# One kernel, five edits: the order of Norm's small matmuls, of the last merge pair and of the pool pairs, common segment ends, and modulation rows at other places

**Profile.** The page is one execution under the profiler, slowest core; times in us unless marked ns, Lnnn a source line. Parts: engine busy times, 40 slices in busy tenths (PEclk is TensorE's granted clock), DMA queues, the critical chain, the costliest instruction groups (busy, mean ns, idle before and its releaser), DMA issues.

```text
span 2624.0 us, 49155 instructions; the slowest of 8 cores (2615.4 to 2624.0 us)
## 1 busy us (share of the span) xinstructions
PE 2442.1 (93%) x15856; PEld 1541.9 (59%) x15872; DVE 1859.9 (71%) x3716; ACT 1316.5 (50%) x2414; POOL 387.9 (15%) x533
## 2 busy tenths in 40 slices
PE   1798999899899999999999999899989999989995
PEld 0365666566556777677565666466645666655663
DVE  4588568997888667873887567976288755697636
ACT  5445234986564334973445323876173322278623
POOL 0110004002310003002200002100221000130011
PEclk9899999999899999999999999899999999999997
DMA  9487446277656455444557433164035433614402
GB/s 255 88 172 189 75 94 107 74 173 172 145 129 154 90 100 89 74 91 98 114 118 148 76 66 67 30 104 72 10 64 106 89 65 64 106 33 81 73 1 72
DMA packets 78105, 257.80 MB, mean 98 GB/s; under 512 B 7712, under 2 KB 20000, under 8 KB 77856
## 3 DMA queue, kind: packets, MB, share of 16 engines
q0 software_dynamic: 46944, 170.41, 38.3%
q1 hardware_dynamic: 30912, 84.26, 10.2%
HBM read 416.65 MB, written 8.39 MB: 162 GB/s over the span
## 4 chain that ended last, share of the span: by engine, by line
PE 76%; DVE 11%; issue 5%; DMA 3%; ACT 3%; SPq 2%; DVEq 0%; POOL 0%; ACTq 0%; POOLq 0%
PE PS L611 76%; DVE xT L578 4%; DMA rows<-wada 3%; SPq L620 2%; DVE segs L595 2%; DVE rows L578 1%; ACT segs L568 1%; ACT hT L568 1%; DVE rows L595 1%; ACT rows L694 1%; DVE big L595 1%; DVE xT L595 1%; DVE lns L578 1%; DMA rows<-wstream 1%; ACT xT L568 0%
## 5 line engine op out<-in xcount | busy, mean ns | idle before, releaser
L611 PE MATMUL PS<-hT,wsl 128*128 128x384 bf16 (+6 forms) x9264 | 1493.3, 315 | 108.3 <-ACT hT L568 71.4
L611 PEld LDWEIGHTS PS<-hT,wsl 128*128 128x128 bf16 x9264 | 901.1, 98 | 614.8 <-issue 148.9
L611 PE MATMUL PS<-big,wsl 128*128 128x384 bf16 (+4 forms) x3888 | 617.7, 313 | 0.0
L611 PEld LDWEIGHTS PS<-big,wsl 128*128 128x128 bf16 x3888 | 379.5, 98 | 201.3
L620 POOL DMA_DIRECT2D wsl<-wstream x290 | 158.6, 548 | 1581.4 <-PE PS L611 1506.6
L568 ACT ACTIVATE segs<-PS,hb 128x384 f32<-128x384 f32 (+3 forms) x288 | 158.5, 555 | 426.0 <-PE PS L611 270.1
L595 DVE SCALAR_TENSOR_TENSOR segs<-segs,vecs_s 128x384 f32<-128x384 f32 (+4 forms) x528 | 306.5, 586 | 61.2 <-ACT segs L568 38.0
L568 ACT ACTIVATE segs<-PS,vecs_s 128x384 f32<-128x384 f32 (+8 forms) x456 | 246.8, 545 | 153.7 <-PE PS L611 149.9
L595 DVE SCALAR_TENSOR_TENSOR segs<-segs,PS 128x384 f32<-128x384 f32 (+3 forms) x288 | 146.7, 520 | 230.2 <-PE PS L611 184.9
L568 ACT ACTIVATE segs<-segs,vecs_s 128x384 f32<-128x384 f32 (+4 forms) x528 | 288.0, 582 | 43.3 <-DVE segs L595 15.6
L595 DVE SCALAR_TENSOR_TENSOR big<-PS,vecs_s,segs 128x384 bf16<-128x384 f32 (+4 forms) x360 | 208.7, 581 | 61.0 <-ACT segs L568 26.4
(11 more groups left out here) (81 smaller groups left out, 1666.2 us busy)
## 6 DMA issues: line engine op xcount, KB each, us to landing
wsl<-wstream POOLq DMA_DIRECT2D x290, 512.0 KB, 6.5
rows<-wada SPq DMA_DIRECT2D x83, 512.0 KB, 6.2
rows<-wstream POOLq DMA_DIRECT2D x34, 512.0 KB, 7.8
big<-wada SPq DMA_DIRECT2D x13, 512.0 KB, 22.2
rows<-xs SPq DMA_DIRECT2D x8, 576.0 KB, 5.7
xT<-xs SPq DMA_DIRECT2D x3, 1536.0 KB, 10.4
y<-xT SPq DMA_DIRECT2D x3, 1536.0 KB, 6.0
rows<-wpool SPq DMA_DIRECT2D x8, 512.0 KB, 7.7
```

The lines of the kernel that those rows point to most:

```text
L611: R.op("pe", lambda e, oa=oa, la=la, ra=ra, st=st, sp_=sp_: e.matmul(oa, la, ra, start=st, stop=sp_), reads=(la, ra), writes=(oa,), signal ...
```

**Old kernel.**

| what | before |
|---|---|
| median of 3 runs (2625.9 to 2627.57) | 2627.49 us |
| the profiled execution: its own time, and its span on the slowest core | 2625.54 us, 2624.0 us |
| spans of the eight cores | 2615.4 to 2624.0 us |
| mean granted TensorE clock | 0.977 to 0.981 |
| TensorE busy (PE) | 2442.1 us, 93% |
| VectorE busy (DVE) | 1859.9 us, 71% |
| ScalarE busy (ACT) | 1316.5 us, 50% |
| GpSimd busy (POOL) | 387.9 us, 15% |
| chain that ended last, by engine | PE 76%, DVE 11%, issue 5%, DMA 3%, ACT 3% |

**Reference program.**

```python
def layer_norm(x, g, b):
    xf = x.astype(jnp.float32)
    mu = jnp.mean(xf, axis=-1, keepdims=True)
    var = jnp.mean(jnp.square(xf - mu), axis=-1, keepdims=True)
    y = (xf - mu) * lax.rsqrt(var + LN_EPS)
    return (y * g.astype(jnp.float32) + b.astype(jnp.float32)).astype(x.dtype)
...
    c_act = jax.nn.silu(c)
    for l in range(DEPTH):
        ada = (c_act @ w_ada[l] + b_ada[l])[:, None, :]
        sh1, sc1, gt1, sh2, sc2, gt2 = jnp.split(ada, 6, axis=-1)

        h = x * (1.0 + sc1) + sh1
        z = h @ w_in[l] + b_in[l]                       # (B, S, D_IN)
        zb, zc, zx, zu, zv, zp, zg = jnp.split(z, split_points, axis=-1)
        y_a = (zb * causal_dwconv(zc * zx, conv_a[l])) @ w_a_out[l]
        y_b = spatial_gating(jax.nn.gelu(zu), jax.nn.gelu(zv), ln_v_g[l], ln_v_b[l],
                             w_spatial[l], b_spatial[l]) @ w_b_out[l]
        y_c = multiscale_pool(zp, w_pool[l], pool_scale[l])
        g_a, g_b, g_c = jnp.split(jax.nn.sigmoid(zg), 3, axis=-1)
        merged = g_a * y_a + g_b * y_b + g_c * y_c
        x = layer_norm(ALPHA * x + gt1 * (merged @ w_o[l]), ln1_g[l], ln1_b[l])

        h = x * (1.0 + sc2) + sh2
        up_a, up_g = jnp.split(h @ w_up[l] + b_up[l], 2, axis=-1)   # (B, S, D_FF) each
        f = jax.nn.gelu(causal_dwconv(up_a, conv_ffn[l]) + conv_ffn_b[l]) * up_g
        x = layer_norm(ALPHA * x + gt2 * (f @ w_down[l]), ln2_g[l], ln2_b[l])
    return x
```

**Change tried.**

- `Plan.order`: a `loose` node that could start in the same eighth of a microsecond as another is taken first, instead of by its due time; `Plan.due` takes 0.15 us off for a step that crosses engines.
- `mixing`: the pool pairs run 3, 2, 1, 0 instead of 0, 1, 2, 3. The last pair is no longer followed by `w_o` of all segments: for each segment in turn, its two merges are recorded, then `w_o` and Norm of that segment. The scaling of x by ALPHA for the last pair moves ahead of it.
- Segment ends of the first pass (columns 126 to 1152) go from 468 and 810 to 508 and 854, and the loads of x and the first modulation of x follow; layer 1 of that pass keeps 554 and 854.
- The modulation rows leave the spatial-gating loop and go three to a merge chunk; in `ffn` there is a `tick` at every second step instead of every third. The pool weights are loaded at group 3 instead of 5.
- Weight chunks may use the row buffers from `w_o` on instead of from `w_up` on.

```diff
@@ -19,6 +19,7 @@
 ALPHA = (2 * DEPTH) ** 0.25
 EPS = 1e-5
 POOL_W = (2, 4, 8, 16)
+PAIRS = (3, 2, 1, 0)
 TT = 1152
 TOK_IN = 2 * TT
 TOK_OUT = 2048
@@ -73,7 +74,7 @@
             chunk("w_in", r * 8 + c)
     for g in range(8):
         chunk("w_in", 24 + g)
-    for jp in range(4):
+    for jp in PAIRS:
         for j in (2 * jp, 2 * jp + 1):
             chunk("w_in", 40 + j)
         for j in (2 * jp, 2 * jp + 1):
@@ -95,7 +96,7 @@
 
 PLAN = slot_plan()
 NPLAN = len(PLAN)
-FFN_AT = next(i for i, _s in enumerate(PLAN) if _s[0] == "B" and _s[1][0][0] == "w_up")
+WIDE_AT = next(i for i, _s in enumerate(PLAN) if _s[0] == "B" and _s[1][0][0] == "w_o")
 WHERE = {}
 for _i, _s in enumerate(PLAN):
     if _s[0] == "B":
@@ -375,7 +376,7 @@
                         a.due = b.due
             for n in reversed(nodes):
                 for j in n.nexts:
-                    lim = nodes[j].due - nodes[j].cost
+                    lim = nodes[j].due - nodes[j].cost - (0.0 if nodes[j].eng == n.eng else 0.15)
                     if n.due > lim:
                         n.due = lim
 
@@ -428,7 +429,7 @@
                         t = max(t, sorted(p.free[i] for i in b.places())[k])
                     if not ok or t == float("inf"):
                         continue
-                    key = (int(t * 8), n.due, i)
+                    key = (int(t * 8), -1e9 if n.loose else n.due, i)
                     if mine is None or key < mine[0]:
                         mine = (key, t, i)
                 if mine is not None and (best is None or mine[1] < best[1]):
@@ -478,6 +479,10 @@
     return [(lo, lo + step), (lo + step, lo + 2 * step), (lo + 2 * step, hi)]
 
 
+
+CUTS = {126: [(126, 508), (508, 854), (854, TT)], 254: [(254, 554), (554, 854), (854, TT)], 0: thirds(0, TT)}
+
+
 def build_program():
     nc = bass.Bass("TRN2", target_bir_lowering=False)
     es = ExitStack()
@@ -624,7 +629,7 @@
         def V(l, col, n=1):
             return vecs[:, l, col:col + n]
 
-        XB = [(0, 468), (468, 812), (812, TT)]
+        XB = [(0, 508), (508, 854), (854, TT)]
 
 
         loaded = {}
@@ -632,7 +637,7 @@
         def slot_of(l, run, i):
             key = (l, run, i)
             if key not in loaded:
-                wide = i >= FFN_AT
+                wide = i >= WIDE_AT
                 b = Buf(p_w, BF16, "w", 0, NW + NROW if wide else NW, len(p_w.queue.get("row", ())) if wide else None)
                 loaded[key] = b
                 dst = b[:, 0:SLOT]
@@ -650,7 +655,7 @@
         def row_load(src, dt=F32):
             b = Buf(p_w, dt, "row", NW)
             dst = b[:, 0:D]
-            dma("sp", dst, src, lambda b=b: "r%d" % (b.slot - NW), 128 * D * 4, writes=[dst], new=[b])
+            dma("sp", dst, src, lambda b=b: "r%d" % (b.slot - NW), 128 * D * 4, writes=[dst], new=[b], slack=4.0)
             return b
 
         def bank():
@@ -717,7 +722,7 @@
                 ada_dot(0, c, got[c])
                 stt(der[:, 0, 0, c:c + 1], ada[:, 0, 8 + c:9 + c], 1.0, V(0, V_BADA + 8 + c), ALU.add, ALU.add)
                 tt(der[:, 0, 1, c:c + 1], ada[:, 0, c:c + 1], V(0, V_BADA + c), ALU.add)
-                act(hT[:, c, 0:468], xT[:, c, 0:468], AF.Identity, bias=der[:, 0, 1, c:c + 1], scale=der[:, 0, 0, c:c + 1])
+                act(hT[:, c, 0:XB[0][1]], xT[:, c, 0:XB[0][1]], AF.Identity, bias=der[:, 0, 1, c:c + 1], scale=der[:, 0, 0, c:c + 1])
             for lo, hi in XB[1:]:
                 for c in range(8):
                     act(hT[:, c, lo:hi], xT[:, c, lo:hi], AF.Identity, bias=der[:, 0, 1, c:c + 1], scale=der[:, 0, 0, c:c + 1])
@@ -819,7 +824,7 @@
 
 
         def mixing(l, run, c0, first):
-            parts = thirds(c0, TT)
+            parts = CUTS[c0]
             at = lambda col: LEAD + col - c0
             mhi = 256
 
@@ -920,7 +925,7 @@
             if c0 >= 128:
                 stretches = [(c0, 512), (512, 768), (768, TT)]
             for g in range(8):
-                if g == 5:
+                if g == 3:
                     pool_weights()
                 for lo, hi in stretches:
                     n = hi - lo
@@ -951,10 +956,9 @@
                             bsb.view(lambda b, nb=nb, g=g: b[:, g * 128:(g + 1) * 128].rearrange("p (b i) -> p b i", b=1).broadcast_to([128, nb, 128])),
                             ALU.mult, ALU.add, new=[mx])
                     tt(preB[:, g, lo:hi], mx[:, 0:n], u[:, 0:n], ALU.mult)
-                    tick()
-
-
-            for jp in range(4):
+
+
+            for jp in PAIRS:
                 win = POOL_W[jp]
                 qs = []
                 for c in (2 * jp, 2 * jp + 1):
@@ -981,12 +985,10 @@
                     dt_ = seg(BF16)
                     dts.append(dt_)
                     for ci, q in enumerate(qs):
                         sbuf = [seg()]
                         if jp > 0:
                             sbuf.append(seg())
                         x0 = at(lo)
                         sh = 1
                         need = win - 2
                         for lev in range(jp + 1):
@@ -1007,11 +1009,12 @@
                             tt(w, w, corr[:, jp, :], ALU.mult)
                         stt(dt_[:, ci * 400:ci * 400 + n], o[:, 0:n], 1.0 / win, q[:, x0:x0 + n], ALU.mult, ALU.subtract,
                             new=[dt_] if ci == 0 else [])
-                for jj in range(2):
+                def branches(jj, segments):
                     j = 2 * jp + jj
-                    accs = [None] * 3
+                    accs = {}
                     for br, (gm, ym) in enumerate(((48, "w_a_out"), (56, "w_b_out"), (64, None))):
-                        for s, (lo, hi) in enumerate(parts):
+                        for s in segments:
+                            lo, hi = parts[s]
                             n = hi - lo
                             pg = proj(l, run, "w_in", gm + j, hT, lo, hi)
                             th = seg()
@@ -1030,29 +1033,41 @@
                                 tt(accs[s][:, 0:n], accs[s][:, 0:n], th[:, 0:n], ALU.add)
                             else:
                                 tt(mbf[:, j, lo:hi], accs[s][:, 0:n], th[:, 0:n], ALU.add)
+
+                def residuals(cs):
+                    for c in cs:
+                        for lo, hi in parts:
+                            if l == 0:
+                                residual(c, lo, hi, ALPHA, 0.0)
+                            else:
+                                residual(c, lo, hi, der[:, l - 1, 6, c:c + 1], der[:, l - 1, 7, c:c + 1])
+
+                if jp != PAIRS[-1]:
+                    for jj in range(2):
+                        branches(jj, range(3))
+                        tick(3)
+                    residuals((2 * jp, 2 * jp + 1))
+                    if jp == PAIRS[-2]:
+                        residuals((2 * PAIRS[-1], 2 * PAIRS[-1] + 1))
+                    continue
+
+
+                for s, (lo, hi) in enumerate(parts):
+                    for jj in range(2):
+                        branches(jj, [s])
                     tick(2)
-                for c in (2 * jp, 2 * jp + 1):
-                    for lo, hi in parts:
-                        if l == 0:
-                            residual(c, lo, hi, ALPHA, 0.0)
-                        else:
-                            residual(c, lo, hi, der[:, l - 1, 6, c:c + 1], der[:, l - 1, 7, c:c + 1])
-
-
-            for s, (lo, hi) in enumerate(parts):
-                nrm = Norm(lo, hi, hT)
-                for j in range(8):
-                    po = proj(l, run, "w_o", j, mbf, lo, hi)
-                    r = xT[:, j, lo:hi]
-                    stt(r, po, der[:, l, 8, j:j + 1], r, ALU.mult, ALU.add)
-                    nrm.feed(j)
-                nrm.finish(lambda c: der[:, l, 2, c:c + 1], lambda c: der[:, l, 3, c:c + 1])
+                    nrm = Norm(lo, hi, hT)
+                    for j in range(8):
+                        po = proj(l, run, "w_o", j, mbf, lo, hi)
+                        r = xT[:, j, lo:hi]
+                        stt(r, po, der[:, l, 8, j:j + 1], r, ALU.mult, ALU.add)
+                        nrm.feed(j)
+                    nrm.finish(lambda c: der[:, l, 2, c:c + 1], lambda c: der[:, l, 3, c:c + 1])
 
 
         def ffn(l, run, c0, first, last_out, between=None):
-            parts = thirds(c0 - 2, TT) if first else thirds(c0, TT)
-            if first:
-                parts[0] = (c0, parts[0][1])
+            parts = list(CUTS[c0 - 2 if first else c0])
+            parts[0] = (c0, parts[0][1])
 
             def upA(c, s):
                 lo, hi = parts[s]
@@ -1091,7 +1106,7 @@
                 held.append((c, s, upA(c, s)))
                 if len(held) > SK:
                     upG(*held.pop(0))
-                if i % 3 == 2:
+                if i % 2:
                     tick()
                 if i >= 24 and (i - 24) % 4 == 0:
                     cc = (i - 24) // 4
@@ -1158,8 +1173,9 @@
 
         C = lambda l, k: (lambda: ada_chunk(l, k))
```

(7 more changed lines are left out.)

**Outcome.** Run time went down by 3.5%.

| | before | after |
|---|---|---|
| median, us | 2626.69 (4 runs) | 2536.12 (4 runs) |
| ratio, 95% interval | 1 | 0.9651 (0.9634 to 0.9668) |
| profiled execution: time, span, us | 2625.54, 2624.0 | 2534.56, 2533.0 |
| mean granted TensorE clock | 0.977 to 0.981 | 0.993 to 0.994 |
| TensorE busy, us | 2442.1 | 2406.7 |

The kernel is about 91 us faster. The spans differ by 91.0 us: TensorE's idle time fell by 55.6 us and its busy time by 35.4 us, with the same number of matmuls.

The account below looks back on a forecast made before the run. TensorE, busy for 93% of the span, was taken as the bound. Net 12 us at the mixing ends, about 5 from modulation rows and about 5 from segment end and ones-matmuls: 22 off 2627.5, forecast 2606 us, range 2588 to 2633.

Parts of the forecast that it names:

- The change moves none of TensorE's work away, so only its idle time can be won: Whole kernel: TensorE, busy for 93% of the span, keeps all its work, so a win can come only from idle time.
- The granted clock of 0.89 to 0.94 at the four mixing ends: Ends of the four mixing calls: the clock falls to this while VectorE is busy about 55 of 60 us.
- The waits at the four mixing ends: TensorE idles 9.3, 8.0, 7.8 and 9.3 us there; nearly all 34 us go as first Norms run beneath matmuls.
- Twelve new joins: Output projection right behind each segment's last merges: 1.5 us for each of twelve, 18 us, plus some 4 us for Norm steps.
- The rival: Last merges: Norm steps on near-full VectorE make twelve joins cost 4 us each, 48 us; 2641 us; chance of slower 0.16.
- The earlier ones-matmuls with the common segment end: First feed-forward's end, where TensorE idles 10.1 us, and partly the other joins: about 5 us won.
- The modulation rows: Two stretches with these rows, where TensorE idles 14.4 and 4.1 us: moving them wins about 5 us of the 18.

**Why the prediction was right or wrong.**

The main cause: the feed-forward halves now start almost without a wait and at full clock, which is 60.0 us of the 91, and it takes two parts of the change together: the interleaving (segment by segment, the last merges, then output projection and Norm) and Norm's ones-matmuls taken as soon as they are ready. With the interleaving alone the kernel was no faster than before (ratio 1.0006, 0.9974 to 1.0038): its feed-forward halves were 25 us shorter, its mixing halves 32 us longer. With the ones-matmuls alone it won 16 us, and the feed-forward halves together stayed within 1.1 us of their length. With both it won 63 us (ratio 0.9759), and the feed-forward halves were 62.8 us shorter, with neither the pair order nor the segment ends changed. In the old order three projections run back to back, and the ones-matmuls, however early they may go, wait for VectorE, 4.20 us in one place. In the interleaved order VectorE has the time, but TensorE's products go in recorded order, and by their due time the first segment's ones-matmuls stood behind the next merges, 13.5 us behind the projection that they follow. Its Norm, late by that, then delayed the next sums on VectorE, and the last segment's ones-matmuls came 26.6 us behind.

The prediction was right in direction and far short in size: 22 us forecast, 91 measured, outside the range of 2588 to 2633 us.

- "The change moves none of TensorE's work away, so only its idle time can be won" is the step that failed. Busy time fell by 35.4 us for the same matmuls, 27.4 of it in the feed-forward halves. Behind the old waits TensorE ran at its lower clock for a while (granted 0.50 for 44 us of the four halves before, for 3 us after), which by estimate is at most about 20 of the 27.4 us; the rest goes with matmuls that stood alone, each waiting for its own chunk of a Norm's result, and are counted 0.32 us instead of 0.163. The granted clock of 0.89 to 0.94 at the four mixing ends was quoted, and no price was put on it. In the 100 us behind the third mixing half, 520 matmuls took 92.16 us before, 177 ns each, and 614 took 99.94 after, 163 ns each. With the interleaving alone eight matmuls of 384 columns took 2.77 us shortly behind a wait of 5.22 us, at a granted clock of 0.50, and 1.46 us in a full stretch. The Trainium skill's page "TensorE: Matmul & The Clock Gate" says in Part 1, "What's actually happening", that the array runs at 1.2 GHz by default and at 2.4 GHz once it has been busy. The trace agrees with the two levels: 2.77 us is 1.9 times 1.46.
- The waits at the four mixing ends, 34.4 us, were to go nearly all: the feed-forward halves lost 32.6 us of idle time. That is right in size, but the reason given, the interleaving, brings it only together with the early ones-matmuls: with the interleaving alone 12.7 us of that idle time went. The ones-matmuls were priced in another term, so that this size came out was in part luck.
- Twelve new joins at 1.5 us and 4 us more, 22 us in all: they measured 23.5 us, 1.6 to 2.5 us a join. The rival, joins of 4 us behind a full VectorE, did not come. Yet the waits are not the whole cost: taken out of the change again, the interleaving left the mixing halves 35 us shorter and the feed-forward halves 62 us longer (one core each), so both sides of that balance were put too low.
- The earlier ones-matmuls with the common segment end were given 5 us. The ones-matmuls alone won 16, and 8.6 us of that is the tail, which has one Norm instead of two behind the last product; the tail was not in the sum at all.
- The modulation rows were given 5 us. Starting the first of them five ticks later, alone, won 11 us (ratio 0.9958). The prediction priced the stretch from 140 us on and left out the 15.43 us at 74 to 90 us, where TensorE stood behind VectorE, and VectorE for 21.44 us behind a row's transfer.

The two parts together (63 us) and the rows' later start (11 us) make 74 of the 91 us if they add, which was not run. The pair order, the segment ends, the other ticks and the wider weight slots were not run alone; the remaining 17 us or so are not divided among them. All of it lies outside the feed-forward halves, which with the two parts alone were as short as after the whole change (957.2 and 960.0 us).

**What to carry to other kernels.**

Price a wait of TensorE by the busy time behind it too: compare the mean of the same matmuls in the disturbed stretch with that in a full one. When work is interleaved to hide a chain, look at what starts that chain: here two small matmuls that TensorE's order put behind the next block gave all of it back. And look first at the longest single waits of the span, the start and the tail among them.

**What the hardware showed that was not expected.**

Matmuls that ran slower cost nearly as much as the waits in front of them: 27.4 us of busy time beside 32.6 us of idle time in the four feed-forward halves, of which by the estimate above at most about 20 us are the lower clock. And with all eight cores in dense matmuls the granted clock could stay at 1.00 for a whole half: in the third feed-forward half after the change it was 1.00 on every core, and TensorE of core 0 was busy for 258.83 of 258.89 us.
